# Two projection steps in halves among the modulation units, with filler products, in an eight-core mixer layer

## The edit

Step 0 now takes weight units 0 and 2, and step 1 units 1 and 3, so that the first half of each (tiles 0 to 3) needs only units 0 and 1. TensorE runs these halves between modulation units 12 to 15, and the second halves after the last turn. The modulation rows go to the side banks instead of `blk[1]`, which step 1 now fills early. Own tokens are handed on tile by tile instead of in pairs. `keep_busy` writes products of the identity with itself into a bank that nobody reads; 34 of them stand between the modulation units and after the last first-half product. One more projection unit is loaded ahead of modulation units 13 to 15, and units 4 and 5 ahead of the first other chunks.

```diff
+    steps[0].units, steps[1].units = [0, 2], [1, 3]
@@ loads
                 load_mod(2)
                 load(0)
-                load_mod(3)
+                load_mod(3, 1)
                 load(1)
+                load_mod(3, 2, 3, 4)
                 load(2)
+                load(3)
                 sp.dma_start(x1, x_ctx).then_inc(x_loaded[1], 16)
-                load(3)
                 sp.dma_start(cst[:, N_FIRST:], consts[:, N_FIRST:]).then_inc(more_const_loaded, 16)
+                load(4)
+                load(5)
                 load_x(2, 0)
                 load_x(2, 1)
-                load(4)
-                load(5)
@@ ScalarE
-                high_pair(0)
-                high_pair(1)
+                high_tile(2)
+                high_tile(3)
                 split(0)
-                high_pair(2)
-                split(1)
-                high_pair(3)
-                split(2)
+                high_tile(4)
+                high_tile(5)
+                for n in range(1, 4):
+                    split(n)
+                high_tile(6)
+                high_tile(7)
@@ TensorE
-                        last = nc.tensor.matmul(blk[1][q:q + 32, j % 2, cols], csil[:, 4 * half + k, :], w_mod_at(m)[:, k * DH:(k + 1) * DH],
+                        last = nc.tensor.matmul(side[2 + j % 2][q:q + 32, cols], csil[:, 4 * half + k, :], w_mod_at(m)[:, k * DH:(k + 1) * DH],
...
+                def keep_busy(n, bank):
+
+                    for _ in range(n):
+                        nc.tensor.matmul(bank[:, 0:P], ident, ident, start=True, stop=True)
...
+                mod_products(11)
+                keep_busy(3, blk[1][:, 1, :])
                 turn_rows(2)
-                for m in range(13, MOD_UNITS):
-                    mod_products(m)
-                q0 = STEPS[0]
-                pe.wait_ge(w_split, 1)
-                pe.wait_ge(pair_ready, 1)
-                first_products(q0, 0)
+                keep_busy(5, blk[1][:, 1, :])
+                mod_products(12)
+                keep_busy(2, blk[1][:, 1, :])
+                first_products(STEPS[0], 0)
+                first_products(STEPS[0], 1)
+                first_products(STEPS[0], 2)
+                first_products(STEPS[0], 3)
+                mod_products(13)
+                first_products(STEPS[1], 0)
+                mod_products(14)
+                first_products(STEPS[1], 1)
+                mod_products(15)
+                first_products(STEPS[1], 2)
                 turn_rows(3)
-                for K in range(1, KT):
...
+                first_products(STEPS[1], 3)
+                keep_busy(3, side[0])
+                first_products(STEPS[0], 4)
...
+                first_products(STEPS[1], 7)
@@ VectorE
                 low_pair(1)
                 take_rows(2)
+                make_mod(2)
                 split(0)
-                make_mod(2)
                 modulate_pair(2)
                 low_pair(2)
+                split(1)
                 take_rows(3)
                 make_mod(3)
+                split(2)
                 modulate_pair(3)
-                split(1)
                 low_pair(3)
-                split(2)
+                split(3)
```

More of the change, by code:

```diff
@@ L333, in build @@
                              "h32_done", "hhi_done", "h_ready", "half_made"))
-        first_sq, first_tree, pair32, pair_hi, pair_ready = (sem(n) for n in ("first_sq", "first_tree", "pair32", "pair_hi", "pair_ready"))
+        first_sq, first_tree, tile32, tile_hi, tile_ready = (sem(n) for n in ("first_sq", "first_tree", "tile32", "tile_hi", "tile_ready"))
         stage_act, stage_dve, rows_full, rows_copied, gates_done = (
@@ L447, in ahead @@
             if s.i < FIRST["kv"]:
-                return [2 * s.i + 3, 2 * s.i + 4]
+                return [2 * s.i + 3, 2 * s.i + 4] if s.i else [4]
             if s.i == FIRST["kv"]:
@@ L485, in load, with load_mod @@
                     sp.dma_start(w_raw(n), w_units[n]).then_inc(w_loaded[SLOT[n]], 16)
-                def load_mod(j):
-                    for m in range(PER_PAIR * j, PER_PAIR * (j + 1)):
+                def load_mod(j, *which):
+                    for n in which or range(1, PER_PAIR + 1):
+                        m = PER_PAIR * j + n - 1
                         sp.dma_start(w_mod_at(m), w_mod[m]).then_inc(m_loaded[m], 16)
@@ L695, in high, with high_tile @@
                     nc.scalar.activation(chunk_part(0, c), chunk_raw(1, c), ACT.Copy).then_inc(hhi_done, 1)
[L697 to L701, removed]
+                def high_tile(k):
+                    act.wait_ge(tile32, k + 1)
+                    nc.scalar.activation(hown[0][:, k, 0:TOK], hown_raw[1][:, k, 0:TOK], ACT.Copy).then_inc(tile_hi, 1)
                 def evacuate(s):
@@ L784, in _ @@
                 square(0)
+                high_tile(0)
+                high_tile(1)
                 act.wait_ge(wif_loaded, 16)
                 nc.scalar.activation(few_if[0], wif, ACT.Copy).then_inc(wif_hi, 1)
-                high_pair(0)
-                high_pair(1)
+                high_tile(2)
+                high_tile(3)
                 split(0)
-                high_pair(2)
-                split(1)
-                high_pair(3)
-                split(2)
+                high_tile(4)
[4 more added lines that the diff above has]
+                high_tile(7)
                 for s in STEPS:
@@ L874, in first_products @@
                     n = s.units[uu]
+                    if k == 0:
+                        pe.wait_ge(w_split, n + 1)
+                    pe.wait_ge(tile_ready, K + 1)
                     for f in range(2):
@@ L878, in first_products @@
                                                     hown[r][:, K, 0:TOK], start=(K == 0 and q == 0), stop=(K == KT - 1 and q == 2))
-                    return last
+                    if k == 3:
+                        last.then_inc(w_used, 1)
                 def last_products(s):
@@ L1144, in _ @@
                 pe.wait_ge(c_silu, 1)
-                for m in range(3):
-                    mod_products(m)
+                mod_products(0)
                 pe.wait_ge(const_loaded, 16)
+                keep_busy(2, blk[1][:, 1, :])
+                mod_products(1)
                 sum_squares(0)
+                mod_products(2)
+                keep_busy(2, blk[1][:, 1, :])
+                spread(0)
                 mod_products(3)
+                keep_busy(1, blk[1][:, 1, :])
                 mod_products(4)
@@ L1151, in _ @@
                 turn_rows(0)
-                spread(0)
-                for m in range(5, 9):
-                    mod_products(m)
-                turn_rows(1)
-                for m in range(9, 13):
-                    mod_products(m)
-                turn_rows(2)
-                for m in range(13, MOD_UNITS):
-                    mod_products(m)
-                q0 = STEPS[0]
-                pe.wait_ge(w_split, 1)
-                pe.wait_ge(pair_ready, 1)
-                first_products(q0, 0)
@@ L1165, in _ @@
-                turn_rows(3)
-                for K in range(1, KT):
[L1167 to L1173, removed]
+                mod_products(5)
+                keep_busy(2, blk[1][:, 1, :])
+                mod_products(6)
@@ new lines, in _ @@
+                keep_busy(3, blk[1][:, 1, :])
+                mod_products(7)
+                keep_busy(3, blk[1][:, 1, :])
+                mod_products(8)
+                turn_rows(1)
+                mod_products(9)
+                keep_busy(4, blk[1][:, 1, :])
+                mod_products(10)
+                keep_busy(4, blk[1][:, 1, :])
+                mod_products(11)
+                keep_busy(3, blk[1][:, 1, :])
+                turn_rows(2)
+                keep_busy(5, blk[1][:, 1, :])
@@ new lines, in _ @@
+                mod_products(12)
+                keep_busy(2, blk[1][:, 1, :])
+                first_products(STEPS[0], 0)
[8 more added lines that the diff above has]
+                first_products(STEPS[1], 2)
+                turn_rows(3)
@@ L1175, in _ @@
+                first_products(STEPS[1], 3)
+                keep_busy(3, side[0])
+                first_products(STEPS[0], 4)
+                first_products(STEPS[0], 5)
+                first_products(STEPS[0], 6)
+                first_products(STEPS[0], 7)
+                first_products(STEPS[1], 4)
+                first_products(STEPS[1], 5)
+                first_products(STEPS[1], 6)
+                first_products(STEPS[1], 7)
                 for s in STEPS:
@@ L1178, in _ @@
                         pe.wait_ge(more_const_loaded, 16)
-                    if i:
+                    if i > 1:
                         block_products(s, SCALED_AT[i])
@@ L1310, in take_rows @@
                         dve.wait_ge(mod_turned, j - 1)
-                    nc.vector.tensor_copy(mod_rows[:, j % 2, :], blk[1][:, j % 2, :]).then_inc(rows_taken, 1)
```

(24 more changed lines are left out.)

## What the kernel has to compute

```python
mod_ctx = jax.nn.silu(c_ctx)[None] @ w_ada[l] + b_ada[l]
mod_lat = jax.nn.silu(c) @ w_ada[l] + b_ada[l]

shift, scale, gate = jnp.split(mod, 3, axis=-1)
h = rmsnorm(x, norm_g) * (1 + scale[:, None]) + shift[:, None]
q, k, v, o, z_a, g_if, u, v_b, z_b, g_a, g_b = split_cols(h @ w_in)
# then the matrix-memory branch, the spatial-gating branch, and
return x + gate[:, None] * (merged @ w_out), Cn, nn_, mn
```

## Baseline

| | before |
|---|---|
| median of 3 timed runs | 832.8 us (831.81 to 921.15) |
| profiled execution, slowest core (core 1) | 847.1 us |
| profiled span, cores 0 to 3 | 845.9, 847.1, 827.4, 829.6 us |
| profiled span, cores 4 to 7 | 832.0, 831.2, 831.7, 828.6 us |
| mean granted clock, core 1; core 2; core 4 | 0.949; 0.993; 0.978 |
| PE busy on the page (core 1) | 814.8 us, 96% |
| core 4, PE waits for `mod_a` from DMA | 12.0 us in 3 waits, the longest 10.4 |
| core 4, PE waits for `mod_b` from DMA | 3.4 us in 1 wait |
| core 4, PE waits for `mod_rows` from VectorE | 1.5 us in 1 wait |

### One profiled run, no edit

One profiled execution on the slowest core, in us unless ns is written; L12 is line 12 of the kernel. 1 busy time (PEld: TensorE's weight loads), 2 busy tenths in 40 slices (PEclk: granted clock), 3 DMA queues, 4 the chain that ended last, 5 costly groups with the idle time before them and its releaser, 6 DMA issues.

```text
span 847.1 us, 13169 instructions; the slowest of 8 cores (827.4 to 847.1 us)
## 1 busy us (share of the span) xinstructions
PE 814.8 (96%) x5050; PEld 730.4 (86%) x5050; DVE 397.8 (47%) x677; ACT 274.2 (32%) x403; POOL 74.2 (9%) x77
## 2 busy tenths in 40 slices
PE   3899999999999999999999999999979999999995
PEld 1499999998998888888888888887979999999995
DVE  2665857876741224232333233313334654666763
ACT  1265657567541013111211121111324233222242
POOL 1042614300000000000000000000020000000011
PEclk9788888888999999999999999999998999999997
DMA  8988766555661003100310024200476445235651
GB/s 258 334 299 243 225 203 189 163 175 154 192 182 66 1 0 100 50 1 1 90 39 22 1 74 151 100 1 8 131 229 202 152 128 151 75 107 171 187 164 53
DMA packets 29885, 107.39 MB, mean 127 GB/s; under 512 B 3544, under 2 KB 3800, under 8 KB 28544
## 3 DMA queue, kind: packets, MB, share of 16 engines
q1 hardware_dynamic: 26208, 90.44, 34.5%
q0 software_dynamic: 3328, 14.85, 5.6%
q10 hardware_dynamic: 288, 1.26, 0.6%
HBM read 97.22 MB, written 9.32 MB: 126 GB/s over the span
## 4 chain that ended last, share of the span: by engine, by line
PE 92%; DMA 4%; SPq 2%; DVE 1%; issue 1%; POOL 0%; POOLq 0%; DVEq 0%; ACT 0%; ACTq 0%
PE blk L907 36%; PE blk L952 33%; PE blk L923 6%; PE side L1034 5%; DMA mod_b<-w_mod 2%; PE side L1073 2%; SPq L489 1%; DMA bsr<-b_s 1%; PE side L1071 1%; PE side L1006 1%; PE side L1052 1%; PE blk L889 1%; DMA state_d<-run_state 1%; PE blk L877 1%; PE side L1093 1%
## 5 line engine op out<-in xcount | busy, mean ns | idle before, releaser
L907 PE MATMUL blk<-whi,hrem 128*128 128x512 f32 x896 | 283.1, 392 | 0.0
L907 PEld LDWEIGHTS blk<-whi,hrem 128*128 128x128 f32 x896 | 168.3, 188 | 37.7 <-issue 1.7
L952 PE MATMUL blk<-hown,whi 128*128 128x272 f32 (+1 forms) x848 | 180.8, 310 | 0.0
L907 PE MATMUL blk<-wlo,hrem 128*128 128x512 f32 x448 | 174.9, 390 | 0.0
L1266 DVE TENSOR_TENSOR wlo<-wlo_raw,whi 128x1024 fp32r<-128x1024 f32 x111 | 140.1, 1283 | 70.8 <-ACT whi L674 68.0
L952 PEld LDWEIGHTS blk<-hown,whi 128*128 128x128 f32 x848 | 148.3, 207 | 0.2
L952 PE MATMUL blk<-hown,wlo 128*128 128x272 f32 (+1 forms) x424 | 134.6, 318 | 0.0
L674 ACT ACTIVATE whi<-wlo_raw 128x1024 fp32r<-128x1024 f32 x111 | 114.3, 1051 | 61.0 <-DMA wlo_raw<-w_units 60.9
L1361 DVE SCALAR_TENSOR_TENSOR kslot<-blk,ew,kslot 128x256 fp32r<-128x256 f32 x56 | 27.1, 483 | 219.3 <-ACT vslot L725 219.3
L723 ACT ACTIVATE kslot<-blk,ew 128x256 fp32r<-128x256 f32 x56 | 26.6, 475 | 263.0 <-PE blk L907 247.9
L907 PEld LDWEIGHTS blk<-wlo,hrem 128*128 128x128 f32 x448 | 84.2, 188 | 17.2
(11 more groups left out here) (278 smaller groups left out, 980.2 us busy)
## 6 DMA issues: line engine op xcount, KB each, us to landing
wlo_raw<-w_units SPq DMA_DIRECT2D x111, 512.0 KB, 4.2
hrem_raw<-x_rem SPq DMA_DIRECT2D x14, 512.0 KB, 6.4
mod_a<-w_mod SPq DMA_DIRECT2D x12, 512.0 KB, 14.8
own_d<-stage SPq DMA_DIRECT2D x20, 272.0 KB, 4.8
wlo_end_raw<-w_units SPq DMA_DIRECT2D x9, 512.0 KB, 4.3
hrem_raw<-w_gate SPq DMA_DIRECT2D x4, 1024.0 KB, 6.1
run_state<-state POOLq DMA_DIRECT2D x4, 514.0 KB, 5.7
state_d<-run_state POOLq DMA_DIRECT2D x4, 514.0 KB, 4.2
```

What stands on the lines that cost most here:

```text
L907: last = nc.tensor.matmul(b[:, c, :], hrem[l][:, 2 * s.g + c, K, :], w_part(r, n)[:, k * 512:(k + 1) * 512], start=(K == 0 and q == 0), st ...
L952: last = nc.tensor.matmul(b[:, f, 0:hi - lo], w_part(l, n)[:, k * DH + f * P:k * DH + (f + 1) * P], src[r][:, K, lo:hi], start=(K == 0 and ...
```

## On the chip

Run time went up by 1.0%.

The changed kernel took 840.35 us (median of 4 runs, 839.78 to 840.7) against 832.36 us before; the ratio is 1.0101, 95% interval 1.0089 to 1.0113. It is 8 us, or 1.0%, slower. The readings of the start come from cores 4 to 7 of one profiled execution each.

What follows compares the result with a forecast made beforehand. TensorE was taken to wait for modulation weights at 333 GB/s before 50 us and be always busy after. Steps ending 5 us earlier at full clock, 2 to 3 if partly, gave 4 us likeliest: 828.8 us, range 826.0 to 832.3.

Steps and rivals of the forecast that it cites:

- It can only fill the waits: TensorE before 50 us: modulation weights come at 333 GB/s, so the change can't bring them sooner, only fill the waits.
- The last rows at 41 us, the low parts at 46.5: VectorE on core 4: takes last modulation rows at 41 us (before 39.3), finishes low parts at 46.5 (before 45.5).
- The halves save 5.9 us of work: First two projection steps: 24 + 24 products, 5.9 us, run before or beside the last modulation rows.
- The fillers lift the clock: First two steps end near 50.5 to 51 us at full clock, 5 us earlier; 2 to 3 us if held partly.
- The strongest way to a slower kernel: Fillers don't lift the clock; 24 half-clock products (5.3 us) ahead of modulation units 13 to 15 delay last tiles: 835 us.
- A gain made before 50 us reaches the end: From 50 us core 4's TensorE is always busy, so what it gains earlier should reach the end nearly undiminished.

Runs made afterwards that it cites:

- the old order: The kernel before, its order, loads and tiles untouched, with the 34 fillers alone in a free bank: 863.49 us against 863.6 for the kernel before there.

## Review

### Why the prediction was wrong

The kernel became 8 us slower (840.35 us against 832.36, ratio 1.0101, interval 1.0089 to 1.0113), where 4 us faster was forecast.

**The main cause.** TensorE became late in the modulation stage, where it had been early. It runs its queue in order, and 34 fillers, 13.2 us of its time on core 4, were put in, 31 of them between the modulation units, against 3.4 + 1.6 = 5.0 us of waits for these weights; and the spread of the norm (products that bring the own tokens' norms to all partitions, from a diagonal that VectorE makes) was put ahead of unit 3, where TensorE waits 0.9 us for that diagonal at 18 us and works with the long durations until near 30 us (two fillers 1.22 us, later 0.71). Unit 12 starts at 39.9 us instead of 33.1 (medians of cores 4 to 7), and everything behind shifts. On core 4, counted from the first product, that is 11.6 us of fillers ahead of unit 12 and 1.1 us of new waits, against 6.4 us of waits for weights and rows that are gone and some 0.5 us of shorter work. Runs on a second chip show it from several sides: without the fillers unit 12 starts at 33.6 us; with the spread alone put back it starts at 37.2; and in the old order, where the same fillers cost nothing (unit 12 at 32.7 us, 863.49 us against 863.6 of the kernel before on that chip), moving the sums of squares and the spread ahead brings unit 12 to 37.4 us and the time to 867.48 (against 864.04). By the run with the spread put back its place makes some 40% of the delay at unit 12; the rest stays with the fillers in the new order, and TensorE also waits 1.4 us for the rows there on core 4, with long durations behind it. Whether it is the wait that keeps the clock down stays open: with the spread in its old place, one core in each of two kernels had long durations until 28 us without such a wait. At the end of step 1 the fillers in the new order cost 3.0 us net of what they win by the clock in the first halves.

**The second cause.** In both kernels ScalarE squares the context chunk behind its work on the last two own tiles. These came late, and the squares with them, from 53.4 us on core 4 and not from 46.3; and as half of both steps had run already, TensorE had 4.6 us of work left behind those tiles to cover the squares and their sums, where it had 10.6 before. TensorE then stood idle for 2.0 us behind step 1 for GpSimd's sums, and on five of the eight cores worked at half clock behind it (core 4: granted clock 0.68 from 60 to 65 us). With the squares ahead of those tiles and no fillers the kernel took 864.46 us on the second chip, with them behind 868.31 (845.0 and 850.3 us on the slowest of cores 4 to 7). 3.9 us hang on the place of one ScalarE instruction.

**Do the parts add up?** At the start of the sums of the context squares, behind step 1, the changed kernel is 5.0 us late (60.4 against 55.4, medians of cores 4 to 7). Fillers 3.0, late squares 2.2, the rest of the change -0.2. At the next sums behind step 3 the gap is 6.3 us (74.2 against 68.0), as the wait and the half clock behind step 1 come to bear; from there to the sums of the last chunks, near 165 us, the cores keep it. Of the difference to 8 us in the time of the slowest core a part stays open: the cores end between 829.5 and 839.0 us, and which of them meets a wait of up to 4.4 us for weights behind the keys and values, and a drop of the clock after it, varies.

**"It can only fill the waits."** This is the step that failed. The prediction said that the change can't bring the weights sooner and can only fill the waits, and never put the fillers' own time into the sum. It could have been: the diff has 34 fillers, and the waits before were 5.0 us for weights, 6.5 with the one for the rows. The fillers took 13.2 us. It took for granted that TensorE would still be waiting for the last unit, which was to land 1.6 us later; but TensorE no longer waited for any of units 1 to 15, and on core 4 it came to the last one's last product at 46.8 us, with the weights there already.

**The last rows at 41 us, the low parts at 46.5.** The prediction put VectorE's taking of the last modulation rows at 41 us and the end of its low parts at 46.5. Measured on core 4: 47.4 and 53.1 us (52.12 + 0.96). The distance between the two, 5.7 us, was right (5.5 predicted, with the added weight split); the start was 6.4 us off. Both steps ended at 57.7 us, where 50.5 to 51 was forecast and the kernel before had 56.1.

**The halves save 5.9 us of work.** They did run early and at full clock in the changed kernel: all 96 products, at a median of 288 ns. And the end of the steps followed the low parts by 4.6 us (57.7 against 53.1), nearly the 4 to 4.5 of the forecast, where it was 10.6 before. But without fillers, on core 4, the 24 products of step 0's first half ran at some 0.23 us each ahead of units 13 to 15, 7.7 us from unit 12 to 13 with a wait of 1.4 us, and the last modulation product started at 44.4 us instead of 38.2 (medians of cores 4 to 7). With neither fillers nor late squares, the rest of the change reaches the context sums at 55.2 us, where the kernel before has 55.4. The gain that was forecast from the halves did not appear in any run: work moved ahead of the last modulation units delays just the units that the rest waits for. With the fillers kept and the spread put back the sums start at 57.7 us, or 55.4 without the 2.3 us of the late squares (an estimate from these runs), against 52.7 in the old order with the same fillers.

**The fillers lift the clock.** Right in kind. The granted clock was 1.00 from 30 to 50 us on core 4, against 0.50 and 0.60. From 18 to 29 us it did not: there the durations stayed long. In the old order the fillers were worth something at first: it reached the context sums at 52.7 us against 55.4. By the Trainium skill, page "TensorE: Matmul & The Clock Gate", section "What's actually happening", the default state of the engine is throttled and activity releases the throttle; the runs agree in that on one core a pair of fillers took 1.22 us at 11.7 us, 0.71 at 15.0 and, behind a wait of 1.86 us, 1.22 again at 24.8.

**The strongest way to a slower kernel** was given as fillers that don't lift the clock, 835 us. The half-clock products ahead of units 13 to 15 did appear when the fillers were left out, and cancelled the halves' gain. In the changed kernel itself it was the other way round: the clock was lifted when these products ran, from 40 us on, and the fillers were what cost.

**A gain made before 50 us reaches the end.** For the loss this was right as far as 165 us: from the sums behind step 3 to those of the last chunks both kernels take 93.6 us (medians of cores 4 to 7), and the 6.3 us stay; the profiled spans of these cores differ by 5.3 us (836.8 against 831.5). For a gain the runs do not bear it out: the old order with fillers was 2.7 us early at the context sums and took 863.49 us against 863.6. Its cores 4 to 7 showed a clock of 0.81 from 50 to 60 us; as the kernel before has no trace on that chip, where the 2.7 us went stays open.

### What to carry to other kernels

Filler work on an engine with an ordered queue must be summed like real work: its time at the low clock, against the waits at just those places; where the waits for a resource vanish from the profile altogether, the engine has become the late one. Before pulling an operation that depends on another engine ahead of work that is ready, ask whether it will be waited for, as here the clock stayed low for ten microseconds behind such a wait. And when work is taken from behind a late point, look for the side chain (here square, sum, root) that hangs on the same point: the work that covered it is gone.

### What the runs showed that was not expected

- The clock of the early stretch hangs on small things. In the old order with fillers core 4 had short durations from 15 us on; in the changed kernel, with the same number of fillers up to there, only from near 30 us. The column of the granted clock reads 1.00 from 20 to 30 us in the changed kernel, while a unit takes 1.08 us and later 0.64, so the durations are to be read there, and not the column.
- On five cores of two runs a wait of some 1.86 us for the diagonal came while durations were short, and ten microseconds of long ones followed it. A core of the run with the spread put back kept the full clock through a wait of 1.09 us for a transfer at 17 us and lost it behind one of 1.35 us that ended at 26.4.
- GpSimd's three additions over the context squares took 3.07 us on core 4 before and 5.01 us in the changed kernel, where VectorE split weights at the same time (2.77 us with the squares early):

```profile
54.58 5.01 POOL L564 TENSOR_TENSOR hown_raw<-hown_raw 128x512 f32<-128x512 f32 x3 [37.27 <-ACT hown_raw L683]
...
62.22 2.33 DVE L1323 TENSOR_SCALAR rdiag<-cst,rcol 128x128 f32<-128x128 f32 x1 [0.52 <-POOL rcol L575]
```

  The Trainium skill, page "SBUF — State Buffer", section "SBUF: two separate sides", has GpSimd and VectorE share a pair of ports that one of them holds for a whole instruction, in the case of a VectorE operation with two inputs in the on-chip memory, as the weight split is. The 5.01 us agree with that; no run took the splits away to show it. The diagonal of 128x128, 0.28 us on core 4 before, took 2.33 us beside GpSimd's next additions; the longest of the kernel before took 2.43 us.
